# Down projection of a SwiGLU layer: slab splits two ahead, set pairs of the next part in mid-part, combinations ahead of set pairs

### Which function is being tuned?

```python
def swiglu(xn, p):
    return (jax.nn.silu(xn @ p['ffn_w_gate']) * (xn @ p['ffn_w_up'])) @ p['ffn_w_down']

def decoder_layer(...):
    ...
    f = swiglu(rmsnorm(x, p['norm_ffn_pre']), p)
    x = x + rmsnorm(f, p['norm_ffn_post'])
```

### What was edited?

It reorders the instruction streams of ScalarE, VectorE and GpSimd in the down projection; no arithmetic is changed. `down_high` and `down_low` of slab n+2, not n+1, are in iteration n. The first two set pairs of a part are loaded and split in the middle of the part before (`set_load_at`). `first_product` and the combination (`down_out`, `last_out`) stand ahead of set pairs, and where there are none the combination follows the split of slab n+2. GpSimd makes the last hidden sums after the sums of slab UP+3, and not ahead of those of slab UP+2.

```diff
...
 
         def set_load_at(kp):
 
-            return max(slot_free(kp) + 1, UP + 1)
+            p = next(p for p, (c0, cn) in enumerate(PARTS) if c0 <= 2 * kp < c0 + cn)
+            first = PARTS[p][0] // 2
+            if p and kp < first + 2:
+                return PART_SLAB[p - 1] + 9 + 3 * (kp - first)
+            return slot_free(kp) + 1
 
         SET_AT = {}
         for kp in range(6, HP):
             SET_AT.setdefault(set_load_at(kp) + 1, []).append(kp)
         assert all(n + 1 <= used_at(kp) for n, kps in SET_AT.items() for kp in kps)
+        assert all(set_load_at(kp) > slot_free(kp) for kp in range(6, HP)) and sorted(SET_AT) == list(SET_AT)
 
         def down_tile(n):
 
...
                 raw_, t = down_raw(n), sums_of(n)
                 pool.wait_ge(*down_loaded(n))
                 pool.wait_ge(sem("w_low"), max(n - 1, UP))
-                if n == UP + 2:
+                if n == UP + 3:
                     pool.wait_ge(sem("scaled"), FF)
                 done = 3 * (n - UP)
                 pool.tensor_tensor(t[:, 0:2].rearrange("p s a c -> p a s c"), raw_[:, :, 0:1].to_broadcast([P, 2, 2, P]), raw_[:, :, 1:3],
...
                 hidden_sums(j)
             down_sum(UP)
             down_sum(UP + 1)
-            hidden_sums(HP - 1)
             for w, (p, v, n0, ns) in enumerate(UNITS):
                 for n in range(n0, n0 + ns):
                     if n + 2 < END:
                         down_sum(n + 2)
+                    if n == UP + 1:
+                        hidden_sums(HP - 1)
                     if n == n0 and w:
                         if UNITS[w - 1][0] in (1, 2):
                             add_out(w - 1)
...
             set_load(3)
             set_high_down(0)
             set_high_down(1)
+            first_product(FF - 1)
             set_load(4)
             set_load(5)
             set_high_down(2)
             set_high_down(3)
-            first_product(FF - 1)
-            set_high_down(4)
-            set_high_down(5)
             gated(FF - 1)
             for w, (p, v, n0, ns) in enumerate(UNITS):
                 for n in range(n0, n0 + ns):
-                    if UP + 2 <= n + 1 < END:
-                        down_high(n + 1)
                     for kp in range(6, HP):
                         if set_load_at(kp) == n + 1:
                             set_load(kp)
+                    if n == n0 + ns - 1:
+                        first_product(FF + w)
                     for kp in SET_AT.get(n + 1, ()):
                         set_high_down(kp)
+                    if n + 2 < END:
+                        down_high(n + 2)
+                    if n == UP:
+                        set_high_down(4)
+                        set_high_down(5)
                     if n == n0 and w and UNITS[w - 1][0] == 0:
                         copy_out(w - 1)
                     if n == n0 and w and UNITS[w - 1][0] == len(PARTS) - 1:
                         square_out(w - 1)
-                first_product(FF + w)
             act.activation(y_spare[:], eps_col[:], ACT.Sqrt)
             y_x_copied(0)
             square_out(len(UNITS) - 1)
...
             down_low(UP + 1)
             set_low_down(0)
             set_low_down(1)
+            dve.wait_ge(sem("h_made"), FF - 1)
+            combine(FF - 1)
             set_low_down(2)
             set_low_down(3)
-            dve.wait_ge(sem("h_made"), FF - 1)
-            combine(FF - 1)
             scale(FF - 1)
             hidden(FF - 1, 1, 16 * (FF // 2 - 1))
-            set_low_down(4)
-            set_low_down(5)
             for w, (p, v, n0, ns) in enumerate(UNITS):
+                out = down_out if w < len(UNITS) - 1 else last_out
                 for n in range(n0, n0 + ns):
-                    if UP + 2 <= n + 1 < END:
-                        down_low(n + 1)
-                    for kp in SET_AT.get(n + 1, ()):
+                    kps = SET_AT.get(n + 1, [])
+                    for kp in kps[:1]:
                         set_low_down(kp)
-                if w < len(UNITS) - 1:
-                    down_out(w)
-                else:
-                    last_out(w)
+                    if kps and n == n0 + ns - 1:
+                        out(w)
+                    for kp in kps[1:]:
+                        set_low_down(kp)
+                    if n + 2 < END:
+                        down_low(n + 2)
+                    if n == UP:
+                        set_low_down(4)
+                        set_low_down(5)
+                    if not kps and n == n0 + ns - 1:
+                        out(w)
 
             dve.wait_ge(sem("out_added"), NC - 2)
             for c in (NC - 2, NC - 1):
```

### What did one profiled run look like?

One profiled execution on the slowest core, in us unless ns is written; L12 is line 12 of the kernel. 1 busy time (PEld: TensorE's weight loads), 2 busy tenths in 40 slices (PEclk: granted clock), 3 DMA queues, 4 the chain that ended last, 5 costly groups with the idle time before them and its releaser, 6 DMA issues.

```text
span 3079.4 us, 60352 instructions
## 1 busy us (share of the span) xinstructions
PE 2973.4 (97%) x23609; PEld 2855.1 (93%) x23609; DVE 2166.4 (70%) x2964; ACT 1398.2 (45%) x2125; POOL 701.7 (23%) x588
## 2 busy tenths in 40 slices
PE   8999999999999999999997999999999998999998
PEld 6789999998889999987797999999999998998998
DVE  4544336454766477666367999999999997798888
ACT  5442444334365564434355443343344335555455
POOL 0000000001253000010000221112222226688884
PEclk9999999999999999999998999999999998999999
DMA  7553223232216557886764434444444444334334
GB/s 271 185 185 109 83 72 95 89 95 72 77 30 206 164 185 253 275 322 223 262 211 142 134 120 130 126 123 133 126 130 128 126 126 178 134 127 166 103 114 152
DMA packets 457583, 460.59 MB, mean 150 GB/s; under 512 B 22619, under 2 KB 420988, under 8 KB 449551
## 3 DMA queue, kind: packets, MB, share of 16 engines
q1 hardware_dynamic: 436778, 357.88, 37.1%
q0 software_dynamic: 11712, 69.55, 5.9%
q10 hardware_dynamic: 8944, 31.12, 2.7%
HBM read 416.00 MB, written 42.74 MB: 149 GB/s over the span
## 4 chain that ended last, share of the span: by engine, by line
PE 80%; DVE 9%; ACT 3%; DMA 3%; issue 2%; POOL 1%; ACTq 0%; DVEq 0%; SPq 0%; POOLq 0%
PE ps L3209 17%; PE ps L3618 16%; PE ps L3815 12%; PE ps L3817 12%; PE ps L3816 12%; PE ps L3206 4%; DVE w_low L2059 1%; ACT w_high L1233 1%; DVE set_low L3050 1%; DVE w_lo L3044 1%; DMA w_raw<-in_xa_wo 1%; PE ps L3709 1%; DMA q_wide<-q_mid 1%; DMA set_raw<-h_mid 1%; PE ps L3437 1%
## 5 line engine op out<-in xcount | busy, mean ns | idle before, releaser
L3815 PE MATMUL ps<-set_high,w_hi 128*128 128x260 f32 x3584 | 1020.3, 285 | 40.9 <-DVE w_lo L3044 26.2
L3816 PE MATMUL ps<-set_low,w_hi 128*128 128x260 f32 x3584 | 1017.7, 284 | 0.0
L3817 PE MATMUL ps<-set_high,w_lo 128*128 128x260 f32 x3584 | 1017.6, 284 | 0.0
L2059 DVE TENSOR_TENSOR w_low<-w_raw,w_high 128x1024 fp32r<-128x1024 f32 x354 | 434.9, 1229 | 620.2 <-ACT w_high L1233 619.6
L3815 PEld LDWEIGHTS ps<-set_high,w_hi 128*128 128x128 f32 x3584 | 680.3, 190 | 46.1 <-DVE w_lo L3044 29.7
L3817 PEld LDWEIGHTS ps<-set_high,w_lo 128*128 128x128 f32 x3584 | 681.4, 190 | 0.0
L3816 PEld LDWEIGHTS ps<-set_low,w_hi 128*128 128x128 f32 x3584 | 680.2, 190 | 0.0
L1233 ACT ACTIVATE w_high<-w_raw 128x1024 fp32r<-128x1024 f32 x356 | 377.2, 1060 | 639.7 <-PE ps L3618 299.8
L1797 ACT ACTIVATE w_hi<-raw 128x768 fp32r<-128x768 f32 x168 | 142.3, 847 | 467.0 <-PE ps L3817 467.0
L3209 PE MATMUL ps<-x_high,w_high 128*128 128x260 f32 x1568 | 318.8, 285 | 2.7 <-DVE w_low L2059 2.5
L3209 PE MATMUL ps<-x_low,w_high 128*128 128x260 f32 x1568 | 314.4, 282 | 0.0
(11 more groups left out here) (564 smaller groups left out, 5427.5 us busy)
## 6 DMA issues: line engine op xcount, KB each, us to landing
w_raw<-in_w_in SPq DMA_DIRECT2D x96, 512.0 KB
raw<-in_ffn_w_up SPq DMA_DIRECT2D x176, 256.0 KB, 2.9
raw<-in_ffn_w_gate SPq DMA_DIRECT2D x176, 256.0 KB, 3.2
raw<-in_ffn_w_down SPq DMA_DIRECT2D x176, 256.0 KB, 3.1
w_raw<-in_w_out SPq DMA_DIRECT2D x64, 512.0 KB
w_raw<-in_xa_wq SPq DMA_DIRECT2D x64, 512.0 KB
w_raw<-in_xa_wo SPq DMA_DIRECT2D x64, 512.0 KB
set_raw<-h_mid ACTq DMA_DIRECT2D x22, 910.0 KB, 6.9
```

The source lines that it names most:

```text
L2059: dve.tensor_tensor(w_low[:, slot], w_raw[:, (g.slab0 + jj) % RAW], w_high[:, slot].bitcast(F32), ALU.subtract).then_inc(sem("w_low_ready" ...
L3815: pe.matmul(ps[:, bank, 0:HALF], high, set_high[:, kp, x], start=s + half == 0, stop=False)
L3816: pe.matmul(ps[:, bank, 0:HALF], high, set_low[:, kp, x], start=False, stop=False)
L3817: ins = pe.matmul(ps[:, bank, 0:HALF], low, set_high[:, kp, x], start=False, stop=s == len(tiles) - 1 and half == 1)
```

### How long did it take before?

| what | value |
|---|---|
| time, median of 3 runs | 3082.59 us (3081.88 to 3082.75) |
| profiled execution: its own time, its span | 3081.04 us, 3079.4 us |
| TensorE (PE) busy | 2973.4 us, 97% |
| VectorE (DVE) busy | 2166.4 us, 70% |
| ScalarE (ACT) busy | 1398.2 us, 45% |
| GpSimd (POOL) busy | 701.7 us, 23% |
| chain that ended last | PE 80%, DVE 9%, ACT 3%, DMA 3% |
| granted TensorE clock, mean | 0.987 |
| matmuls of the line that the gate, up and down products share (L3815 to L3817) | 3 x 3584, about 1018 us each line |

### What was expected?

The prediction took TensorE, with gaps, as the bound where the change acts. Gains of 25 us at the start, changes of part and last part, less 5 us for the late combination, gave net 20 us: 3062 us, range 3043 to 3082.

### Faster or slower?

The kernel needs nearly the same time, 0.45% more.

| | before | changed |
|---|---|---|
| time, median | 3082.56 us (5 runs) | 3096.25 us (5 runs, 3094.07 to 3098.53) |
| ratio, 95% interval | | 1.0045, 1.0031 to 1.0060 |
| profiled execution: its own time, its span | 3081.04, 3079.4 us | 3098.53, 3096.9 us |
| TensorE (PE), VectorE (DVE), ScalarE (ACT), GpSimd (POOL) busy | 2973.4, 2166.4, 1398.2, 701.7 us | 2975.5, 2169.1, 1397.8, 704.1 us |
| granted TensorE clock, mean | 0.987 | 0.987 |

The change costs 13.7 us. The instruction counts are the same, busy times differ by under 3 us and the mean clock is the same, so the time went into waits. The profiled execution after is the slowest of its five and 17.5 us longer than the one before. The page after, parts 1 and 4: busy time by engine, and the chain that ended last.

What follows compares the result with a forecast made beforehand.

Steps and rivals of the forecast that it cites:

- the late combination: Down projection: combination behind slab n+2's low half starts 2 to 3 us later; charged 0.15 us per unit, 5 us.
- a slab more of lead for the low halves: Down projection: low halves, whose waits were 26.2 us, get one slab of lead; 4 us of it in the last part.
- The other side as it was put: Late combination stalls bank 1 about 1.2 us in each of 31 units, 37 us: 3095 us; slower by over 0.2%, chance 0.13.
- The start: Start of the down projection: 13.8 us lost before, of which 8 us counted as won.
- The three changes of part: Changes of part: the one at 2840 us, losing 8.2 us, gives back 5 us, the other two 4 us each.
- The last part: Last stretch, losing 10.5 us: VectorE busy 48.45 of 56 us, so lead helps little, 4 us.
- TensorE was the bound with gaps: Where the change acts TensorE is the bound; start, change at 2840 us and last stretch lose 13.8, 8.2 and 10.5 us.

### Why was the prediction wrong?

**The main cause.** A unit is 126 matmuls over three weight slabs (84 over two in the last part), and TensorE may not go on to the next unit's bank 1 before VectorE has made the first combination of the unit before. A slab is summed by GpSimd and then split, the high half by ScalarE and the low half by VectorE. The change puts the combination of a unit on VectorE behind the low half of a slab two ahead. That slab's sums are made by GpSimd, and GpSimd makes them behind work that waits for the combination of the unit before. So combination, GpSimd, ScalarE, low half and next combination form a ring of 16.3 to 17.4 us in parts 1 and 2 of the four, where TensorE needs 15.07 us for a unit, and of 13.8 us in the last part, where a unit took 12.1 us before. With the combination put back ahead of that low half, and all the rest of the change kept, the kernel took 3069.85 us beside 3079.91 us for the kernel before, 10.1 us faster and not 13.7 us slower; TensorE's waits for the combination fell from 32.3 to 1.4 us. With that order alone put into the kernel before, it took 3119.97 us, and these waits were 47.9 us. That GpSimd closes the ring is shown by the two runs that moved only its additions behind one more slab's sums: the addition to the output moved, the changed kernel was 5.8 us slower than the kernel before (ratio 1.0018), and the steady units of parts 1 and 2 took 157.3 us and not 168.4; the addition of squares moved, it was 5.9 us slower (1.0019), and the last part took 70.7 us and not 81.2.

**The step that failed.** The prediction charged the late combination 0.15 us for each of 31 units, 5 us. It followed one chain only: TensorE frees a tile, ScalarE splits, VectorE takes the low half, the combination comes "about when bank 1 is wanted". For part 0 this was right in the changed kernel: its five steady units lost 0.6 us in sum. In the other units the chain that ends last comes from GpSimd, which the prediction did not look at, though POOL stood at 8 tenths in the last slices of the page before. The steady units of parts 1 and 2 lost 17.5 us and the last part 9.5 us: 27.0 us where 5 us were charged for all 31.

The sum also took one swap for two things. It credited the change with a slab more of lead for the low halves, and charged the late combination on its own. But VectorE takes its steps one after the other, and in a unit without set pairs (the hidden activations split for the next part) the one thing that the low half of slab n+2 passes is the combination. The lead and the late combination are one swap: with the combination ahead again no lead is left in such a unit, and TensorE's waits for a low half were 21.8 us, against 26.2 us before and 10.6 us in the changed kernel.

**The other side as it was put.** The strongest way to slower was that the late combination stalls bank 1 by 1.2 us in each of 31 units, 3095 us, and it had a chance of 0.13 with all else that is slower. The wait that it named is the one that came: 32.3 us of waits for the combination, and 1.2 us more in a unit of parts 1 and 2 without a set pair. That the total met the measured 3096.25 us so closely is partly luck. It set 37 us lost against 25 us won; the changed kernel lost 27.0 us and won 9.1. Units with a set pair in mid-part lost 2.3 us, those of the last part 1.6, those of part 0 about nothing, and the delay came by way of GpSimd and not of the tile.

**What was to be won.** 25 us were forecast.
- The start: 8 us forecast, 3.3 us won. The size was right without the late combination: with it ahead again the start was 8.4 us shorter.
- The three changes of part: 13 us forecast (5, 4 and 4), 5.6 us won (2.2, 3.6 and -0.2). With the combination ahead again it was 7.8 us. Part of this was given back: with set pairs in mid-part alone the changes to parts 1 and 2 took 6.2 us less and the steady units 4.1 us more, and the kernel took 3079.86 us beside 3079.91 us. Moving work from a crowded stretch assumes that the other stretch has room. In the steady units of parts 1 and 2 before, VectorE was busy for 12.8 us and GpSimd for 12.7 us of 15.1.
- The last part: 4 us forecast, 9.5 us lost, and with the combination ahead 71.5 us where it took 71.7 us before, so nothing won. The 4 us had no row behind them, only VectorE's share of 48.45 busy us in 56. VectorE's load is not what holds the part at 12.1 us per unit in that run: VectorE is idle for 1.97 us ahead of each combination, and the chain of waits goes through GpSimd's addition of squares, the sums of two slabs and ScalarE, 12.16 us around. What sets the 12.1 us in all of these kernels is open; an estimate stands at the end of the document.

**What was right.** TensorE was the bound with gaps, and the low halves came earlier: waits for them fell from 26.2 to 10.6 us. The sum for all but the late combination was 25 us; the run with the combination ahead shows 10.1 us. The same rest of the change won more where the combination stood behind: the kernel before lost 40.1 us by the late combination alone, the whole change 13.7 us, so it made good some 26 us there. Neither figure holds for the other order.

**What stays open.** Beside what sets the last part's 12.1 us, the small rest that the chain by way of the tile costs was not taken alone. With GpSimd's addition to the output moved, units without a set pair took 15.2 to 15.7 us, which is 0.1 to 0.6 us over TensorE's 15.07 us, but GpSimd's load is in that as well.

### What carries over to other kernels?

Where engines work through fixed instruction streams, a move of one step behind another can close a ring through an engine that neither step runs on. Before such a move, follow the new predecessor back through every engine, one unit far, and add up the ring; if it comes back to the moved step, its length is a bound on the period, whatever the busy shares are. More lead for one step on an engine with a fixed order is less lead for each step that it passes; count the two together. And a pair of places, one crowded and one idle, is judged by the idle time of the engine that will take the work, in the very units that will hold it.

### What did the runs show of the hardware?

GpSimd's addition of 128x1040 elements took 2.42 to 2.44 us in all six cases between 2720 and 2800 us before, but 4.18 us where VectorE had just begun the low half of a set pair (2.05 us, two inputs in SBUF). The low half starts at 2747.71, the addition at 2747.87, and the next GpSimd instruction at 2752.00, so the 4.2 us is real time and not only a reported span. The same 4.1 to 4.2 us stands at all six places of the changed kernel where a set pair's low half is first. It is also why the steady units with a set pair in mid-part have a period of 17.4 us and their neighbours one of 16.3 us: the addition takes 1.75 us longer there, of which some 0.7 us is made up, as the last low half of such a unit waits less for VectorE.

Where GpSimd is first, VectorE is the one that takes longer. Before, VectorE's instruction with two inputs in SBUF, which takes 0.95 us at other places (2635.30), lasted this long behind the start of the addition (2735.57):

```profile
2735.99 2.82 DVE L3041 TENSOR_TENSOR w_lo<-raw,w_hi 128x768 fp32r<-128x768 f32 x1
```

And with the combination ahead the addition starts before the set pair's low half, which then takes 4.30 us and not 2.05:

```profile
2741.27 2.90 POOL L1051 TENSOR_TENSOR ffn_out<-ffn_out,prods 128x1040 f32<-128x1040 f32 x1
```

```profile
2741.79 4.30 DVE L3058 TENSOR_TENSOR set_low<-set_raw,set_high 128x1820 fp32r<-128x1820 f32 x1
```

The Trainium skill, "SBUF — State Buffer", section "SBUF: two separate sides", says that a VectorE instruction with two SBUF inputs and a GpSimd instruction that reads SBUF take a shared pair of ports in turn, each for its whole length, whichever starts first. By that rule the addition behind the set pair would take its 2.43 us and the remaining 1.9 us of the low half, an estimate of 4.3 us, and the 4.18 us in this trace agrees within 0.15 us.

The same numbers show a second thing: a slab's sums on GpSimd take 2.9 us where VectorE is idle for most of the time (1.28, 0.74 and 0.73 us with their gaps, at 3016.82 in the last part) and 3.95 us where VectorE works beside them (2.02, 1.07 and 0.74 us, at 2752.00). The busy times of both engines thus contain waiting for each other, and a POOL at 35 of 40 us is not 35 us of work.

An estimate follows for the last part. At their shortest durations, the instructions of one unit with two inputs in SBUF on VectorE (0.95 and 0.68 us in each of two slabs, 1.24 us for the addition to the output) and all of GpSimd's (two additions of squares at 1.3 us, the sums of two slabs at 2.75 us) sum to about 12.6 us, less some overlap at the ends of records. That is near the period of 12.1 us, which stayed the same under three orders of the streams. If none of these overlapped, their sum would be the bound whatever the order, and neither engine's busy share would show it; no run here tests this.
